# A two-phase MLP with seven block products in place of eight

### What does this kernel compute?

```python
def sq_relu_mlp(h, w1, w2):                      # w1: 1024 x 4096, w2: 4096 x 1024
    return jnp.square(jax.nn.relu(h @ w1)) @ w2
...
    for i in range(DEPTH):                       # DEPTH = 2
        mod = c_act @ ada_w[i] + ada_b[i]        # ada_w[i]: 1024 x 6144
        sh1, sc1, g1, sh2, sc2, g2 = jnp.split(mod, 6, axis=-1)
...
        h = modulate(rmsnorm(x, norm_mlp_g[i]), sh2, sc2)
        x = x + g2[:, None, :] * sq_relu_mlp(h, mlp_w1[i], mlp_w2[i])
```

### What was edited?

The MLP becomes two phases. In the first, all hidden units are made and stored in device memory, split, by 512 KB stores; x is saved to memory ahead of it, since the tiles of x are used as room, and read back at its end. In the second, all down-projections run; each reads its hidden unit back, 1 MB for each half of the tokens, into two buffers. Two of the 16 units are projected as before. For the other 14 the product of 2 by 2 blocks (256 hidden channels, 1024 channels of h, 1024 tokens) is formed from seven block products: four sums of h (T1 to T4) are made once a layer by GpSimd, four sums of the weights (S1 to S4) by VectorE for each unit, and VectorE joins the products. Each product has its operand split ahead, one unit early. Layer 0's ada weights of the next layer are now summed in units 2 to 13 of the second phase, two loads in each. The core of the diff, with the functions of VectorE and TensorE for the fast units:

```diff
+KH2 = KT // 2
+PAIRS = CHUNKS - 2
+SUMS = ("T1", "T3", "T2", "T4")
+PRODUCTS = (("S1", "T1", "D", True), ("A11", "B11", "A", True), ("S2", "T2", "B", True), ("S3", "T3", "C", True),
+            ("A12", "B21", "A", False), ("A22", "T4", "C", False), ("S4", "B22", "D", False))
+BLOCKS = (("22", 1, 1), ("11", 0, 0), ("21", 1, 0), ("12", 0, 1))
...
-    Mhi = sb("Mhi", [P, 2, FT, S], F32R)
-    Mlo = sb("Mlo", [P, 2, FT, S], F32R)
+    MB = sb("MB", [P, 2, FT, NH, 2 * H], F32R)
...
+    hidden = nc.dram_tensor("hidden", (F // P, NH, P, 2 * H), F32).ap()
...
+    def operand_at(base, q):
+        slot, at = (base, q) if q < 4 else (1 - base, q - 4)
+        return Whi[:, slot, at * H:(at + 1) * H], Wlo[:, slot, at * H:(at + 1) * H]
...
+        def mlp(l, with_ada):
+            base = T.n["c"] % 2
+            assert T.n["w"] % 2 == 1 - base
             split(src_in(w1[l], 1))
-            do["up"](T, 0, True)
-            T.add(c=1, **A4)
-            if ada_passes:
+            stream = [(src_in(w1[l], c + 2), c) for c in range(PAIRS)] + [(src_w2(l, 0), PAIRS)]
+            if with_ada:
                 for q in range(4):
-                    ada(0, 5, q)
-                up(1, src_w2(l, 0))
-                mods(0, 5)
-                down(0, src_in(w1[l], 2))
-                up(0, src_w2(l, 1))
-                down(1, src_in(w1[l], 3))
-                passes(1, ada_passes, True)
-            else:
-                passes(0, CHUNKS // 2 - 1, False)
-            up(1, src_w2(l, CHUNKS - 2))
-            down(0, src_w2(l, CHUNKS - 1))
+                    at = 10 + 2 * q
+                    stream.insert(at, (src_ada(0, 5, q), None))
+            fetched, consumed = 0, 0
+            def fetch():
+                nonlocal fetched
+                if fetched < len(stream):
+                    do["fetch"](T, stream[fetched][0], fetched - consumed)
+                    fetched += 1
+            def used():
+                nonlocal consumed
+                T.add(u=1)
+                consumed += 1
+            for _ in range(3):
+                fetch()
+            do["combine"](T, l, 0, base)
+            do["first_up"](T, l, 0)
+            T.add(c=1, a=4)
+            do["combine"](T, l, 1, base)
+            do["ops"](T, base, range(4), None)
+            T.n["uc"] = T.n["un"]
+            do["first_up"](T, l, 1)
+            T.add(c=1, a=4)
+            do["ops"](T, base, range(4, 7), None)
+            used()
+            unit = T.n["u"]
+            do["combine"](T, l, 2, base)
+            for p in range(PAIRS):
+                fetch()
+                while stream[consumed][1] is None:
+                    q = T.n["ada"] % 4
+                    do["fetched_ada"](T, 0, 5, q)
+                    T.add(ada=1)
+                    used()
+                    if q == 3:
+                        do["mods"](T, 0, 5)
+                        T.add(mod=1)
+                    fetch()
+                do["fast"](T, l, p, base, unit, p == PAIRS - 1)
+                T.add(f=1)
+                used()
+                unit = T.n["u"]
+            T.add(w=1)
+            T.n["un"] = T.n["u"]
+            if l == 1:
+                do["rotation"](T)
+            for c in range(CHUNKS - 1):
+                if with_ada and 2 <= c < 14:
+                    for n in range(2):
+                        ada(1, (c - 2) // 2, 2 * (c % 2) + n)
+                step("down", src_w2(l, c + 1), D16, mod[:, l, 5 * KT:6 * KT], l, c)
+                if with_ada and 2 <= c < 14 and c % 2 == 1:
+                    mods(1, (c - 2) // 2)
+        T.add(sp=1)
         norm(1, "pooled")
-        mlp(0, 6)
-        step("down", src_values(0, 0), D16, mod[:, 0, 5 * KT:6 * KT], 1, 0, 2)
...
+            def load_hidden(c, hf):
+                par = c % 2
+                sync.dma_start(MB[:, par, :, hf, :].bitcast(F32),
+                               hidden[2 * c:2 * c + 2, hf].rearrange("f p n -> p f n")).then_inc(m_loaded[par][hf], 16)
...
+            def down(T, gate, l, c, then=None):
+                if c + 2 < CHUNKS:
+                    if c + 2 == CHUNKS - 1:
+                        sync.wait_ge(m_stored["12"], 16 * T.n["f"])
+                    for hf in range(NH):
+                        sync.wait_ge(d_ready, T("d", KT * (hf + 1)))
+                        load_hidden(c + 2, hf)
...
+            def hidden_hi(T, g, n):
+                b = BLOCKS[n][0]
+                full = m_full[b][:]
+                if b == "11":
+                    act.wait_ge(product_done, 7 * g + 5)
+                    reach(act, m_lo, 4 * g - 2)
+                    source = fast_bank("A")
+                else:
+                    act.wait_ge(joined, 5 * g + {"22": 3, "21": 4, "12": 5}[b])
+                    source = full
+                nc.scalar.activation(full, source, ACT.Relu).then_inc(m_relu, 1)
+                act.wait_ge(m_relu, 4 * g + n + 1)
+                nc.scalar.activation(full, full, ACT.Square).then_inc(m_square, 1)
+                act.wait_ge(m_square, 4 * g + n + 1)
+                reach(act, m_stored[b], 16 * g)
+                nc.scalar.activation(m_slot[b][:, 0, :], full, ACT.Copy).then_inc(m_hi, 1)
...
+            def weight_sum(T, g, name, free):
+                s = T.n["u"] % STAGES
+                if name == "S1":
+                    dve.wait_ge(stage_in[s], T.fill() * 16)
+                    if free is not None:
+                        dve.wait_ge(unit_done, free)
+                    out, a, b, op = columns_of(S_sum[:]), raw_block(s, 1, 0), raw_block(s, 1, 1), ALU.add
+                elif name == "S3":
+                    out, a, b, op = raw_block(s, 1, 0), raw_block(s, 0, 0), raw_block(s, 1, 0), ALU.subtract
+                elif name == "S2":
+                    dve.wait_ge(w_sums, 4 * g + 1)
+                    dve.wait_ge(op_lo, 6 * g + 1)
+                    out, a, b, op = columns_of(S_sum[:]), columns_of(S_sum[:]), raw_block(s, 0, 0), ALU.subtract
+                else:
+                    dve.wait_ge(w_sums, 4 * g + 3)
+                    dve.wait_ge(op_lo, 6 * g + 3)
+                    out, a, b, op = columns_of(S_sum[:]), raw_block(s, 0, 1), columns_of(S_sum[:]), ALU.subtract
+                nc.vector.tensor_tensor(out, a, b, op).then_inc(w_sums, 1)
+            def operand_lo(T, g, base, q):
+                hi, lo = operand_at(base, q)
+                dve.wait_ge(op_hi, 7 * g + q + 1)
+                nc.vector.tensor_tensor(columns_of(lo), operand_source(T.n["u"] % STAGES, q), columns_of(hi).bitcast(F32),
+                                        ALU.subtract).then_inc(unit_done if q == 6 else op_lo, 1)
...
+            def join(g, n, out, product, bank, other):
+                dve.wait_ge(product_done, 7 * g + product + 1)
+                nc.vector.tensor_tensor(out, fast_bank(bank), other, ALU.add).then_inc(joined, 1)
+            def hidden_lo(g, n):
+                b = BLOCKS[n][0]
+                dve.wait_ge(m_hi, 4 * g + n + 1)
+                nc.vector.tensor_tensor(m_slot[b][:, 1, :], m_full[b][:], m_slot[b][:, 0, :].bitcast(F32),
+                                        ALU.subtract).then_inc(m_lo, 1)
+            def fast(T, l, p, base, unit, last):
+                g = T.n["f"]
+                def after(q):
+                    if not last:
+                        operand_lo(T, g + 1, base, q)
+                        if q == 0:
+                            weight_sum(T, g + 1, "S2", None)
+                        if q == 2:
+                            weight_sum(T, g + 1, "S4", None)
+                if not last:
+                    weight_sum(T, g + 1, "S1", unit)
+                    weight_sum(T, g + 1, "S3", None)
+                after(0)
+                if p > 0:
+                    hidden_lo(g - 1, 3)
+                after(1)
+                dve.wait_ge(first_copied, g + 1)
+                join(g, 0, U2[:], 2, "B", U1[:])
+                after(2)
+                dve.wait_ge(joined, 5 * g + 1)
+                join(g, 1, U1[:], 3, "C", U2[:])
+                dve.wait_ge(joined, 5 * g + 2)
+                join(g, 2, m_full["22"][:], 0, "D", U1[:])
+                after(3)
+                if last:
+                    weights_lo(T, T.n["u"], T.n["w"], 0, 2)
+                hidden_lo(g, 0)
+                after(4)
+                join(g, 3, m_full["21"][:], 5, "C", U2[:])
+                after(5)
+                hidden_lo(g, 1)
+                join(g, 4, m_full["12"][:], 6, "D", U2[:])
+                after(6)
+                hidden_lo(g, 2)
+                if last:
+                    hidden_lo(g, 3)
...
+            def fast(T, l, p, base, unit, last):
+                g = T.n["f"]
+                for q, (_, side, bank, first) in enumerate(PRODUCTS):
+                    if q < 6:
+                        pe.wait_ge(op_lo, 6 * g + q + 1)
+                    else:
+                        pe.wait_ge(unit_done, unit)
```

(199 more changed lines are left out.)

223 lines of the change are left out of this document (168 added, 55 removed).

### Where does the old version spend its time?

How to read it: one execution, slowest core, us unless ns; L and a number is a source line. 1 busy time by engine, 2 the same in 40 slices (tenths; PEclk the granted TensorE clock), 3 DMA queues, 4 the chain that set the end, 5 groups by cost and what they waited for, 6 DMA issues and landing times.

```text
span 2604.4 us, 33278 instructions
## 1 busy us (share of the span) xinstructions
PE 2553.4 (98%) x12000; PEld 2082.1 (80%) x12000; DVE 1375.6 (53%) x2072; ACT 894.3 (34%) x1394; POOL 284.7 (11%) x283
## 2 busy tenths in 40 slices
PE   8999999999999999999999999999999999999998
PEld 4578888888888788888888888888888897887677
DVE  5864555555454543444444444444652224998873
ACT  2442222222222322333222222222422124887851
POOL 1200000000002100110000000000010001557731
PEclk9899999999999999999999999999999999999999
DMA  7532232323210820322111111110325464345621
GB/s 292 198 113 81 82 113 72 112 74 105 88 64 33 233 55 1 113 81 65 48 49 48 48 48 48 48 48 0 114 73 149 144 157 111 98 109 133 175 73 65
DMA packets 178576, 245.18 MB, mean 94 GB/s; under 512 B 55856, under 2 KB 132784, under 8 KB 178480
## 3 DMA queue, kind: packets, MB, share of 16 engines
q1 hardware_dynamic: 178480, 243.92, 30.3%
HBM read 210.33 MB, written 39.58 MB: 96 GB/s over the span
## 4 chain that ended last, share of the span: by engine, by line
PE 91%; POOL 3%; DVE 3%; issue 2%; ACT 1%; DMA 0%; POOLq 0%; DVEq 0%; SPq 0%; ACTq 0%
PE banks L1906 24%; PE banks L1908 24%; PE banks L1907 24%; PE banks L2379 2%; PE banks L2397 2%; PE banks L1996 2%; POOL probs L939 1%; PE banks L1937 1%; PE banks L2164 1%; PE banks L2366 1%; PE banks L2166 1%; PE banks L2165 1%; PE banks L2367 1%; POOL X L971 1%; PE banks L1967 1%
## 5 line engine op out<-in xcount | busy, mean ns | idle before, releaser
L1906 PE MATMUL banks<-Hhi,Whi 128*128 128x512 f32 x1696 | 668.8, 394 | 4.0 <-ACT TB L1154 2.3
L1908 PE MATMUL banks<-Hhi,Wlo 128*128 128x512 f32 x1696 | 661.6, 390 | 0.0
L1907 PE MATMUL banks<-Hlo,Whi 128*128 128x512 f32 x1696 | 661.6, 390 | 0.0
L1601 DVE SCALAR_TENSOR_TENSOR X<-banks,mod,X 128x512 f32<-128x512 f32 x512 | 381.0, 749 | 211.8 <-PE banks L1908 208.9
L1906 PE MATMUL banks<-Mhi,Whi 128*128 128x512 f32 x1024 | 401.6, 392 | 0.0
L1908 PE MATMUL banks<-Mhi,Wlo 128*128 128x512 f32 x1024 | 399.9, 390 | 0.0
L1907 PE MATMUL banks<-Mlo,Whi 128*128 128x512 f32 x1024 | 399.8, 390 | 0.0
L1906 PEld LDWEIGHTS banks<-Hhi,Whi 128*128 128x128 f32 x1696 | 319.7, 189 | 74.2 <-ACT TB L1154 3.2
L1907 PEld LDWEIGHTS banks<-Hlo,Whi 128*128 128x128 f32 x1696 | 319.6, 188 | 67.7 <-issue 2.4
L1908 PEld LDWEIGHTS banks<-Hhi,Wlo 128*128 128x128 f32 x1696 | 319.3, 188 | 67.4
L1022 ACT ACTIVATE Whi<-stage 128x2048 fp32r<-128x2048 f32 x89 | 169.9, 1909 | 549.0 <-PE banks L1908 541.0
(11 more groups left out here) (202 smaller groups left out, 2813.5 us busy)
## 6 DMA issues: line engine op xcount, KB each, us to landing
stage<-w SPq DMA_DIRECT2D x64, 1024.0 KB, 5.5
stage<-ada_w SPq DMA_DIRECT2D x48, 1024.0 KB, 5.5
stage<-w_in SPq DMA_DIRECT2D x13, 1024.0 KB, 6.5
stage<-sgu_in SPq DMA_DIRECT2D x8, 1024.0 KB, 7.0
x_saved<-X SPq DMA_DIRECT2D x16, 512.0 KB, 2.6
QS<-q_heads SPq DMA_DIRECT2D x32, 256.0 KB, 4.6
KH<-k_heads SPq DMA_DIRECT2D x32, 256.0 KB, 5.5
KL<-k_heads SPq DMA_DIRECT2D x32, 256.0 KB, 6.6
```

What stands on the lines that cost most here:

```text
L1601: nc.vector.scalar_tensor_tensor(out=X[:, k, half(hf)], in0=Dn[:, i % D_BANKS, :], scalar=gate[:, k:k + 1], in1=X[:, k, half(hf)], op0=ALU ...
L1906: nc.tensor.matmul(out_bank, whi, xhi, start=start, stop=False)
L1907: nc.tensor.matmul(out_bank, whi, xlo, start=False, stop=False)
L1908: return nc.tensor.matmul(out_bank, wlo, xhi, start=False, stop=stop)
```

### What were the times without the change?

| quantity | before |
|---|---|
| time, median of three runs | 2602.84 us |
| span of the profiled execution | 2604.4 us |
| PE busy | 2553.4 us, 98% of the span |
| DVE busy | 1375.6 us, 53% |
| ACT busy | 894.3 us, 34% |
| POOL busy | 284.7 us, 11% |
| chain that ended last | PE 91%, POOL 3%, DVE 3%, issue 2%, ACT 1% |
| DMA over the span | 245.18 MB, mean 94 GB/s |
| granted clock of TensorE, mean | 0.989 |

### Faster or slower?

Slower: a run takes 7.2% more time than it did.

The changed kernel takes 2791.66 us (median of four runs, 2786.01 to 2794.91) against 2602.98 us before: 1.072 times as long, 95% interval 1.0702 to 1.0737, 189 us slower. The direction was as forecast; the size was not, and the time lies above the range.

The account below looks back on a forecast made before the run. The prediction took TensorE, busy for 98% of the span, to bound the kernel. Matmuls saved (-76 us) against boundaries (30), start and phase change (8), ada waits (102) and w2 waits (16) gave +80, taken lower: 2670 us, range 2600 to 2725.

Parts of the forecast that it names:

- The saving: Fast units of the up phase: 84 matmuls in place of 96, 336 fewer over 28 units, saving 76 us.
- The ada wait: Layer 0's down phase: ada loads issued late keep TensorE standing 8.5 us in each of twelve units, 102 us.
- sum of +80: Whole kernel: -76 + 30 + 8 + 102 + 16 us, taken a little lower for the forecast time.
- The boundaries: Between fast units: TensorE waits about 1.1 us for the last join; 26 boundaries and two phase ends, 30 us.
- the clock: TensorE's pace behind waits in the down phases: the prediction had no term for it.
- the start of each MLP: Up phase: saved x and sums at the start, priced together with the change to the down phase at 8 us.
- units without ada: Down phase: the w2 load comes late in the same way, about 1 us in each of 16 units.
- The strongest other way: Down phase: ada loads in place in time, only boundaries and phase ends paid, 2565 us; faster overall given 0.14.

### Why was the prediction right in direction and wrong in size?

**The main cause.** The kernel became 189 us slower mainly because the new down phase starts its loads too late. SyncE issues in order; the load of a hidden unit waits for TensorE's last tile, and the ada and w2 loads of the next unit stand behind it. TensorE then waits for drained banks, 135 us in all, and behind each long wait its matmuls run at half the clock for 2.8 to 6.0 us; the distances between their starts are 42 us longer than before, most of it for this. With those loads issued one unit earlier, and the same bytes moved, the time fell from 2791.66 to 2629.19 us, by 162.5 us; in the profiles 124.6 us of waits and 38.1 us of these distances went. That is 162.5 of the 189 us.

**The saving was right.** 336 matmuls at 0.227 us from start to start are 76 us. With the late loads, the single buffer of the first tiles and the shared bank all mended, a fast unit took 19.3 us against 19.1 us of bare matmuls, and the kernel 2588.07 us against 2605.12 us before. Of the other 59 us, some 45 us are waits of TensorE that the two MLPs did not have before (47 us against 2).

**The ada wait was right, in mechanism and in size.** The prediction put the second ada unit's landing 10.6 us after the end of a unit and made of it a stall of 8.5 us in each of twelve units, 102 us. The trace shows 6.4 to 9.0 us in these twelve, 94.8 us together. In the unit that was followed step by step the second load landed 10.6 us after the last tile and TensorE stood 8.51 us. The forecast was then taken 13 us under its sum of +80, as loads might land sooner; the twelve waits came out 7 us shorter than in the sum.

**The boundaries were right.** Foreseen: 1.1 us at each, 30 us. Measured: 27.5 us (26.6 for the last join of a unit, 0.9 for another join).

**The step that failed first: the clock.** The sum charged a wait at its own length and put nothing, without a reason, for the pace behind it. Behind each of the fourteen waits of 6.4 to 13.6 us in the down phases the granted clock was 0.50, with starts 0.43 us apart; after one of them 14 matmuls started in 5.85 us where 26 would have. The term of 42 us in which this stands was not in the sum at all; 37.5 us are matmuls that started at the lower clock.

**The second: the start of each MLP.** The prediction gave 8 us to the saved x, the sums at the start and the phase change together. The first fast product alone waited 19.3 us in each MLP, 38.6 us. Eight tiles pass through one buffer, at 4.03 us each. They begin late, behind split sums of h for which VectorE's operations with two SBUF inputs took up to 1.8 us in place of 0.75 while GpSimd subtracted, and halfway they wait for the operands of the first fast unit. With two buffers the wait fell to 11.7 us and the kernel's time by 18.7 us; what makes the rest is read from the timeline and was not isolated.

**The third: units without ada.** Sixteen of them were given about 1 us each, 16 us; the trace has 40.4 us (135.2 less the 94.8 of the ada units). Sixteen waits sum to 17.6 us, as foreseen. The other two, ahead of the second unit of each layer's down phase, were 9.3 and 13.6 us: the w2 load stood behind the last stores and reloads of the up phase. That is the same wait in SyncE's queue, at a place where it was not looked for, and with the loads early it went too. The three together (42, 31 and 24 us more than foreseen) are 97 of the 109 us between the sum of +80 and the measured 189.

**The strongest other way, 2565 us with the ada loads in place in time, was not what the kernel does.** With the loads made early the time is still 2629.19 us, 64 us above it. About 31 us of these are the two starts (38.6 us, which that sum had at 8 us with everything else around them), and 10.6 us are waits for a drained bank that are left.

### What carries over to other kernels?

When loads and waits share one issuing queue, write down for each load what the queue must have waited for before it, and issue what the next stage needs ahead of any wait on the present stage; a change that moves the same bytes lost 162 us by this order alone. When a forecast has TensorE wait for long, as for 6.4 to 13.6 us here, price the matmuls behind the wait at half the pace for some microseconds (2.8 to 6.0 us here). And follow the first pass through every new buffer by itself: a single buffer with a store in its loop sets a pace of its own.

### What did the hardware show that was not expected?

- Behind all fourteen waits of 6.4 to 13.6 us in the down phases TensorE was granted half its clock (0.50), for 2.8 to 6.0 us, and 1.00 from then on. Waits of nearly the same length differed: behind one of 8.51 us it was 6.0 us, behind one of 8.45 us 3.4 us. A wait of 0.8 us (533.7 to 534.5 us) showed a clock of 1.00 in it and behind it.
- While GpSimd subtracted tiles in SBUF, VectorE's operations with two SBUF tiles as inputs took 1.1 to 1.8 us in place of 0.75, and a split of 2048 columns 3.38 in place of 2.29; those with one SBUF tile and one PSUM bank stayed at 0.74 us. The Trainium skill (GPSIMD Engine Reference, "Key points") says that GpSimd shares its SBUF interfaces with VectorE and contends with instructions that have two SBUF inputs; the trace agrees on both sides of that line, 1.1 to 1.8 us in place of 0.75 with two SBUF inputs, 0.74 us unchanged with one. No run took GpSimd's work away, so the link is read from the timing.
